# Mixture-of-experts encoder layer: last two turns interleaved, expert rows loaded behind the last weight, last expert's rows added by a selection product

## The edit

The last two turns: the second weight of the last turn but one is loaded between the two halves of the last turn's first weight, and TensorE does half of fc1 of the last turn, fc2 of the turn before, then the other half of fc1. The rows of all tokens are loaded on the weights' queue, behind the last weight, in four pieces of 2 MB that wait for all scatters but the last. The last turn's rows are not scattered: their places in `expert_rows` are filled with zeros in the first turns, and the rows are moved within the chip and multiplied with a matrix that has a row's gate in the column of its token. The other rows are weighed and added by matmuls of 32 columns, four side by side; the residual is added by a product with the identity, so that the whole sum lies in PSUM. The gates go through DRAM to come into the order of the rows: two stores in runs of 4 floats, one load of 2048 single floats, and one indirect gather. The last norm's chain is shortened and stores half tiles.

```diff
 # SP
-            with sp.Fori(1, n_it - 1) as it:
+            with sp.Fori(1, n_it - 2) as it:
                 load_w1(it + 1, sp.snap((it + 1) % E))
                 load_w2(it, sp.snap(it % E))
+            for k in range(PAIRS):
+                if k == PAIRS // 2:
+                    load_w2(n_it - 2, E - 2)
+                sp.wait_ge(w1_used, n_it * PAIRS + (k + 1 - 2 * PAIRS))
+                load_pair(E - 1, k)
             load_w2(n_it - 1, E - 1)
+            sp.wait_ge(last_zeroed, 16 * NB)
             for i in range(NT):
-                sp.wait_ge(out_ready, i + 1)
-                sp.dma_start(out_rows[P * i:P * (i + 1), :], X0v[:, i, :]).then_inc(out_stored, 16)
+                if i == 0:
+                    sp.wait_ge(y_stored, n_it * (16 * NB) - 16 * NB)
+                if i >= NT // 2:
+                    sp.wait_ge(w1_used, n_it * PAIRS + (i + 1 - PAIRS))
+                sp.dma_start(yg[:, NT * i:NT * (i + 1), :],
+                             y_rows[TOPK * P * i:TOPK * P * (i + 1), :].rearrange("(j p) n -> p j n", p=P)).then_inc(yg_landed[i], 16)
+            # then out_rows in halves of a tile
 # GpSimd
+            nc.gpsimd.tensor_copy(last_slot, slot_table[:, bass.ds(n_it * NB - NB, NB)]).then_inc(last_slots, 1)
+            for b in range(NB):
+                pool.indirect_dma_start(out=y_quarters, out_offset=bass.IndirectOffsetOnAxis(ap=last_slot[:, b:b + 1], axis=0),
+                                        in_=no_rows, in_offset=None, ...).then_inc(last_zeroed, 16)
             with pool.Fori(1, n_it - 2) as it:
                 gather(it + 2)
                 scatter(it)
+            pool.indirect_dma_start(out=last_gate, out_offset=None, in_=gate_of_row, ...).then_inc(last_gates, 16)
             scatter(n_it - 2)
             scatter(n_it - 1)
-            scatter(n_it)
-            for i in range(NT):
-                add_first(i)
 # ScalarE
+            act.dma_start(gates_dram.rearrange("(i p) k -> p i k", p=P), cut(gatew, 0, NT, TOPK)).then_inc(gates_stored, 16)
+            act.dma_start(main_dram.rearrange("(i p) k -> p i k", p=P), cut(main_gate, 0, NT, TOPK)).then_inc(gates_stored, 16)
+            # after E // 4 - 1 turns:
+            act.dma_start(main_rows.rearrange("p (j a) -> p j a", a=1),
+                          main_dram.rearrange("(j t) (k a) -> (t k) j a", t=TB, a=1), allow_slow_non_contiguous=True).then_inc(main_landed, 16)
-            act.wait_ge(y_stored, n_it * (16 * NB))
-            for i in range(NT):
-                act.dma_start(yg[:, i, 0:2], y_dram[P * i:P * (i + 1), 0:2]).then_inc(yg_front[i], 16)
-                act.dma_start(yg[:, i, 2:4], y_dram[P * i:P * (i + 1), 2:4]).then_inc(yg_back[i], 16)
+            act.wait_ge(y_ready, n_it + 1)
+            for g in range(2, CG):
+                for b in range(NB):
+                    act.activation(yL[TB * b:TB * (b + 1), g, :], yS[TB * g:TB * (g + 1), b, :], ACT.Copy).then_inc(late_moved, 1)
 # VectorE
-            for n in range(TOPK * NT):
-                nc.vector.tensor_scalar(gate_diag[:, n, :], ident[:], gw[:, i, k:k + 1], None, ALU.mult).then_inc(diags_ready, 1)
+            gates_of_late_rows()
...
+            late_selections()
+            spread_b2(n_it - 1)
+            take_y(n_it - 1)
             spread_b1(n_it)
             swiglu(n_it)
             turn_a(n_it, into=last_aT)
-            spread_b2(n_it - 1)
-            take_y(n_it - 1)
             spread_b2(n_it)
             take_y(n_it)
+            move_late_rows(0)
+            move_late_rows(1)
 # for each tile
+                dve.wait_ge(combined, i + 1)
                 for n in range(D // BANK):
-                    nc.vector.tensor_tensor(half, half, ps[:, 2 * i + n, :], ALU.add).then_inc(combined_read, 1)
-                    piece_statistics(NORM2 + i, n, half)
+                    piece_statistics(NORM2 + i, n, ps[:, b + n, :])
...
-                layer_norm_center(NORM2 + i, t)
+                step(nc.vector.scalar_tensor_tensor(out=X0v[:, i, :], in0=ps[:, b:b + 2, :].rearrange("p b n -> p (b n)"),
+                                                    scalar=stat[:, s0 + 12:s0 + 13], in1=gain[:], op0=ALU.subtract, op1=ALU.mult))
...
+                for n in range(D // BANK):
+                    t = X0v[:, i, BANK * n:BANK * (n + 1)]
+                    nc.vector.scalar_tensor_tensor(out=t, in0=t, scalar=y, in1=bias[:, BANK * n:BANK * (n + 1)], op0=ALU.mult, op1=ALU.add).then_inc(out_ready, 1)
 # TensorE
+            fc1_rows(n_it, last_blocks, 0)
+            fc1_rows(n_it, last_blocks, 2)
+            pe.wait_ge(aT_turned, n_it - 1)
+            pe.wait_ge(y_ready, n_it - 1)
+            fc2(n_it - 1, fore_blocks)
+            fc1_rows(n_it, last_blocks, 4)
+            fc1_rows(n_it, last_blocks, 6)
...
+            residual(2)
+            residual(0)
+            residual(1)
             fc2(n_it, last_blocks, acts=last_aT)
+            main_rows_of(0)
+            main_rows_of(1)
+            pe.wait_ge(late_moved, CG * NB)
+            late_rows(0)
+            late_rows(1)
+            residual(3)
+            main_rows_of(2)
+            late_rows(2)
+            main_rows_of(3)
+            late_rows(3)
```

More of the change, by code:

```diff
@@ L85, in build_program @@
     x1_quarters = x1_dram.rearrange("t (g n) -> (t g) n", g=CG)
+    gates_dram = nc.dram_tensor("gates", (S, TOPK), F32, kind="Internal").ap()
+    main_dram = nc.dram_tensor("main_gates", (S, TOPK), F32, kind="Internal").ap()
+    gate_of_row = gates_dram.rearrange("t (k a) -> (t k) a", a=1)
+    y_rows = y_dram.rearrange("t k n -> (t k) n")
     y_quarters = y_dram.rearrange("t k (g n) -> (t k g) n", g=CG)
@@ L261, in build_program @@
         yS = cut(rest, Y_AT, NB, YW)
-        gate_diag = place_oh
-        yg = big[:, 0:NT * TOPK * D].rearrange("p (i k n) -> p i k n", i=NT, k=TOPK)
+        QROWS = TB * TOPK
+        NQ = S // TB
+        assert QROWS == P and NQ * D <= W1_COLS and 2 * FF * KD == NT * 4 * FF
+        yg = cut(big, 0, NQ, D)
+        row_gate = cut(gate_area, 0, NQ, TB)
+        slot_gate = gate_area[:, 4 * S:5 * S]
+        yL = cut(rest, SPARE_AT + KF * CAP, CG, YW)
+        token_row = hn[:, 0:S]
+        no_rows = hn[:, S:S + YW]
+        fourth = hn[:, S + YW:S + YW + TB]
+        SMALL_AT = 16
+        main_gate, main_rows = (chan_rows[:, SMALL_AT + 16 * n:SMALL_AT + 16 * (n + 1)] for n in range(2))
+        last_slot = chan_rows[:, SMALL_AT + 32:SMALL_AT + 36].bitcast(U32)
+        last_rows_f, own_block = chan_rows[:, SMALL_AT + 36:SMALL_AT + 40], chan_rows[:, SMALL_AT + 40:SMALL_AT + 44]
+        last_row, last_int = (chan_rows[:, SMALL_AT + n:SMALL_AT + n + 1].bitcast(U32) for n in (44, 45))
+        last_token, last_gate, last_iter, own_row = (chan_rows[:, SMALL_AT + n:SMALL_AT + n + 1] for n in (46, 47, 48, 49))
+        last_round = chan_rows[:, SMALL_AT + 50:SMALL_AT + 51].bitcast(I32)
         ps = ctx.enter_context(nc.psum_tensor("ps", [P, 8, BANK], F32))
@@ L338, in build_program @@
         x1_scaled = sem("x1_scaled")
-        first_added = sem("first_added")
-        diags_ready = sem("diags_ready")
         combined = sem("combined")
-        combined_read = sem("combined_read")
         slots_read = sem("slots_read")
@@ L374, in build_program @@
         y_stored = sem("y_stored")
-        yg_front = [sem(f"yg_front{i}") for i in range(NT)]
-        yg_back = [sem(f"yg_back{i}") for i in range(NT)]
+        yg_landed = [sem(f"yg_landed{i}") for i in range(NT)]
+        gates_ready = sem("gates_ready")
+        gates_stored = sem("gates_stored")
+        main_landed = sem("main_landed")
+        late_consts = sem("late_consts")
+        last_slots = sem("last_slots")
+        last_rows = sem("last_rows")
+        last_zeroed = sem("last_zeroed")
+        last_gates = sem("last_gates")
+        late_moved = sem("late_moved")
+        row_gates = sem("row_gates")
+        slot_gates = sem("slot_gates")
         var2_ready = sem("var2_ready")
@@ L379, in build_program @@
         centred = sem("centred")
-        scaled = sem("scaled")
         ln2_landed = sem("ln2_landed")
@@ L404, in build_program @@
         S_AT = [(2, 0), (3, 0), (4, 0), (4, 256)]
+        SUM_AT = [0, 2, 6, 4]
         NORM0, NORM_H = 0, NT
@@ L522, in _ @@
             n_it = sp.snap(sp.value_load(more_iter[0:1, 0:1], min_val=0, max_val=(ROUNDS - 1) * E) + E)
-            with sp.Fori(1, n_it - 1) as it:
+            with sp.Fori(1, n_it - 2) as it:
                 load_w1(it + 1, sp.snap((it + 1) % E))
                 load_w2(it, sp.snap(it % E))
+            for k in range(PAIRS):
[3 more added lines that the diff above has]
+                load_pair(E - 1, k)
             load_w2(n_it - 1, E - 1)
+            sp.wait_ge(last_zeroed, 16 * NB)
             for i in range(NT):
-                sp.wait_ge(out_ready, i + 1)
-                sp.dma_start(out_rows[P * i:P * (i + 1), :], X0v[:, i, :]).then_inc(out_stored, 16)
```

(144 more changed lines are left out.)

## The computation

```
logits = xt @ w_router + b_router
top_val, top_idx = top_k(logits, 4);  gate = softmax(top_val)
for each expert e, for the rows routed to it:
    h = x_rows @ w_e1[e] + b_e1[e]                  # 1024 -> 2048
    a = clamped_swiglu(h)                           # 2048 -> 1024
    y_rows = a @ w_e2[e] + b_e2[e]                  # 1024 -> 1024
y[token] += y_rows * row_gate                       # 4 rows for each token
out = layer_norm(2 ** 0.25 * x + y, ln2_g, ln2_b)
```

## Baseline

| what | value |
|---|---|
| time, median of 3 runs | 1624.73 us (1623.63 to 1625.05) |
| the profiled execution's own time | 1620.66 us |
| its span | 1618.9 us |
| PE busy | 1438.6 us, 89% of the span |
| DVE busy | 606.3 us, 37% |
| POOL busy | 347.5 us, 21% |
| chain that ended last | PE 62%, DMA 31%, DVE 3% |
| read from HBM | 469.59 MB |

### Its profile

One profiled execution on the slowest core, in us unless ns is written; L12 is line 12 of the kernel. 1 busy time (PEld: TensorE's weight loads), 2 busy tenths in 40 slices (PEclk: granted clock), 3 DMA queues, 4 the chain that ended last, 5 costly groups with the idle time before them and its releaser, 6 DMA issues.

```text
span 1618.9 us, 28900 instructions
## 1 busy us (share of the span) xinstructions
PE 1438.6 (89%) x12008; PEld 637.6 (39%) x12009; DVE 606.3 (37%) x1049; ACT 141.2 (9%) x227; POOL 347.5 (21%) x390
## 2 busy tenths in 40 slices
PE   7999999999999988989987687897799999999745
PEld 6744444444444643333322222332233333344222
DVE  5034344210003645434434533443443354334326
ACT  4011322110000010000000000000000000000001
POOL 1060000000000022422322332332233233223225
PEclk9999999999999999999999999999999999999997
DMA  5522100163114389999999999999999999999946
GB/s 188 182 85 73 51 1 0 46 194 91 46 46 169 121 321 415 420 423 423 421 423 424 421 422 424 422 421 422 424 422 421 424 423 421 423 402 423 425 161 255
DMA packets 94327, 474.32 MB, mean 293 GB/s; under 512 B 15022, under 2 KB 60854, under 8 KB 68696
## 3 DMA queue, kind: packets, MB, share of 16 engines
q1 hardware_dynamic: 79520, 445.09, 68.1%
q0 software_dynamic: 12240, 16.86, 2.9%
q10 hardware_dynamic: 2536, 11.94, 1.9%
HBM read 469.59 MB, written 20.97 MB: 303 GB/s over the span
## 4 chain that ended last, share of the span: by engine, by line
PE 62%; DMA 31%; DVE 3%; issue 2%; ACT 1%; POOL 0%; SPq 0%; DVEq 0%; POOLq 0%; ACTq 0%
DMA big<-in_w_e 30%; PE ps L1554 19%; PE ps L1580 10%; PE ps L1407 7%; PE ps L1328 5%; PE ps L1437 3%; PE ps L1465 3%; PE ps L1289 3%; PE ps L1421 3%; PE ps L1415 1%; PE ps L1356 1%; PE ps L1374 1%; PE ps L1645 0%; DMA rest<-x_rows,P 0%; PE ps L1481 0%
## 5 line engine op out<-in xcount | busy, mean ns | idle before, releaser
L1554 PE MATMUL ps<-big,rest 128*32 128x512 f32 x5024 | 562.4, 597 | 90.2 <-DMA big<-in_w_e 83.5
L1554 PEld LDWEIGHTS ps<-big,rest 128*32 128x32 f32 x5024 | 159.3, 110 | 479.7 <-issue 478.8
L1580 PE MATMUL ps<-big,rest 128*32 128x256 f32 x5120 | 287.2, 380 | 36.5 <-DMA big<-in_w_e 31.6
L1580 PEld LDWEIGHTS ps<-big,rest 128*32 128x32 f32 x5120 | 166.3, 110 | 166.9 <-issue 43.4
L1164 DVE MEMSET stat<- 128x1 f32 x31 | 1.8, 59 | 490.7 <-PE ps L1554 490.7
L621 POOL DMA_INDIRECT rest<-x_rows,idx x124 | 151.4, 1221 | 58.3 <-issue 31.9
L633 POOL DMA_INDIRECT expert_rows<-rest,slot x128 | 126.6, 989 | 61.4 <-issue 33.2
L805 ACT ACTIVATE rest<-rest 128x1024 f32<-128x1024 f32 x32 | 33.9, 1060 | 919.3 <-DVE rest L1147 919.3
L617 POOL COPY idx<-P 128x4 uint32 (+1 forms) x31 | 5.8, 186 | 469.8 <-DVE rest L1165 461.4
L1328 PE MATMUL ps<-big,rest 128*128 128x512 f32 x192 | 82.8, 593 | 2.8 <-ACT big L683 2.8
L1165 DVE STREAM_TRANSPOSE rest<-rest 128x1024 f32<-128x1024 f32 x31 | 64.4, 2077 | 11.1 <-issue 11.1
(11 more groups left out here) (237 smaller groups left out, 1098.0 us busy)
## 6 DMA issues: line engine op xcount, KB each, us to landing
big<-in_w_e SPq DMA_DIRECT2D x189, 2048.0 KB, 25.4
rest<-in_w_in SPq DMA_DIRECT2D x14, 1024.0 KB, 5.2
big<-expert_rows ACTq DMA_DIRECT2D x8, 1024.0 KB, 11.9
gate_area<-in_w_in SPq DMA_DIRECT2D x8, 512.0 KB, 5.4
rest<-in_w_in SPq DMA_DIRECT2D x8, 512.0 KB, 4.6
big<-in_w_out SPq DMA_DIRECT2D x1, 4096.0 KB, 13.2
X<-in_x SPq DMA_DIRECT2D x4, 512.0 KB, 9.5
gate_area<-in_w_branch_mlstm SPq DMA_DIRECT2D x4, 512.0 KB, 6.4
```

Source lines behind the costliest of these rows:

```text
L1554: last = mm(ps[TB * g:TB * (g + 1), h0 + b, :], rows[:, k, b, :], w1, start=(k == 0), stop=(k == end))
L1580: last = mm(ps[TB * g:TB * (g + 1), 4 + b // 2, YW * (b % 2):YW * (b % 2 + 1)], acts[:, k, b, :], W2[:, k, YW * g:YW * (g + 1)], start=(fi ...
```

## Measured

Run time stayed within half a per cent, down by 0.26%.

The kernel after takes 1617.75 us (median of 19 runs, 1614.99 to 1621.04), the kernel before 1622.06 us in the 19 runs beside it. The ratio is 0.9974 (95% interval 0.9967 to 0.9981): faster by a quarter of a per cent, 4 us. The span of the profiled execution went from 1618.9 to 1615.0 us.

A forecast was written before the change was run, and what follows sets the result against it. The weight stream was taken to bound the kernel where the change acts, then a chain to the end. With 20 us gained at the end and 6 us lost to small packets, it predicted 1611 us, range 1599 to 1621.

The forecast's parts named there:

- 20 us gained at the end: After the last weights: the chain to the end sums to 1599 us, 20 us below the span of 1618.9.
- small packets: In the full weight stream: 2048 packets of 4 bytes, 1024 of 16 and 512 zero rows cost at most 14 us, 6 taken.
- The other packets (gate stores, zero rows): In the full stream: 1024 packets of 16 bytes and 512 zero rows of 1 KB, priced within the 6 us for packets.
- The end's chain: From the sixth weight piece near 1551 through fc2, selection product, four VectorE tiles and the store: end at 1599 us.
- the last quarter of fc1: Last turn: the sixth piece lands near 1551 and its matmuls take 3.64 us; forecast end 1554.7.
- the way to the turned activations: After the last fc1: takes 8.6 us, no longer covered by another turn's fc2.
- The last fc2: After the turned activations: two halves of 3.66 us each, 7.3 in all.
- From its end to VectorE's first tile: After the last fc2: bias addition, moves and one selection product, together about 6 us by estimate, reaching 1577.
- The four tiles: VectorE's final work: 4.8 us a tile remain of 7.45, four tiles 19 us.
- the store: At the very end, after VectorE: 3.1 us.
- The row loads: Behind the last weight: six more pieces of 4.8 us land by 1580, before VectorE wants the last tile, so hidden.
- The interleaving of the last turns: Last two turns: the sixth piece becomes the last quarter of fc1, still landing near 1551, with the following 8.6 us uncovered.

## Afterwards

### Why the prediction was too optimistic: the fetch of the gates held a bias load back, and the end gained less

The main cause of the measured outcome, a gain of only 4 us, is that the fetch of the gates in 2048 packets of 4 bytes stands ahead of a bias load on ScalarE's DMA queue. It takes back 10 us of the 14 that the new end gains: with the stores and the fetch alone added to the kernel before, the time rose from 1622.4 to 1632.8 us, and with the same packets spread over 16 turns the changed kernel took 1611.7 instead of 1617.8.

The prediction was 1611 us, from 20 us gained at the end and 6 us lost to small packets. The runs give 14 and 10, a net gain of 4 us instead of 14. In numbers 4 of the 10 us between come from the packets, whose 6 us were taken for a mechanism that cost next to nothing, and 6 from the end, whose chain was right and whose terms were too short. A time near the forecast would not have confirmed its sum: with the fetch in long packets the kernel took 1609.7 us, with nearly nothing lost in the stream and 12.6 us gained at the end. Point by point:

- **The small packets: the step that failed.** The prediction priced them as time of the DMA engines, by the 61 ns of a packet of the indirect queue, at most 14 us, 6 taken. Their engine time is much less. From 806 to 860 us, beginning as the fetch was issued, the queues of the kernel after show (packets, MB, share of 16 engines; q1 carries the weights, q10 ScalarE's loads):

```profile
q1 hardware_dynamic: 1479, 21.51, 94.8%
...
q10 hardware_dynamic: 1408, 0.01, 1.5%
```

1.5% of 16 engines' 54 us by 1408 packets is 9 ns each, 1.2 us an engine for all 2048. What costs is the order: the engines take one packet of each queue in turn. From 860 to 870 us, with the fetch under way all the time, the counts are equal:

```profile
q1 hardware_dynamic: 289, 4.21, 99.5%
q10 hardware_dynamic: 289, 0.00, 1.6%
```

A weight packet occupies an engine for 0.55 us (94.8% by 1479). With 128 small packets an engine that makes some 70 us by estimate; VectorE had the bias 80 us after the fetch was issued. The Trainium skill, "DMA: Bandwidth & Descriptors", section "Queues, rings and completion order", says that each engine round-robins between its queues packet by packet; the counts of this trace agree. The prediction did not follow the dependence behind it, from the bias to VectorE, from VectorE to TensorE, from TensorE to the place for the next weight: TensorE stood for 25.4 us. The weights under way covered the first 20 us or so of the wait; then the stream ran at 0.55 of its time for 20 us, and 10 us stayed lost.
- **The other packets (gate stores, zero rows) cost nothing that lasted.** They delayed turn 3 by 11.9 us, TensorE standing 7.7 for VectorE (14.8 us in the kernel before with the stores and without the zero rows), but the engines of the DMA stayed at 1.01 there, and by turn 9 the kernel with the fetch in long packets was level with the one before. The 512 zero rows, counted as added, take the place of the 512 rows of the scatter that fell away: the indirect queue has 12,272 packets instead of 12,240.
- **The end's chain was the right one, its size was not: 14 us gained instead of 20.** With the stream's 10.1 us taken off, the last quarter of fc1 ended at 1555.7 (forecast 1554.7) and the way to the turned activations took 8.5 us (8.6). The last fc2 took 10.9 us from 1574.38 instead of 7.3, 3.05 of it a stop in its second half for which the trace names no releaser. From its end to VectorE's first tile it was 7.0 instead of about 6, with eight copies on ScalarE (3.47 us) as the longest part. The four tiles took 20.3 instead of 19, the store 2.5 instead of 3.1. Together they put the end 5.8 us behind the forecast one. The fc2, mis-sized by 3.6 us, is the largest of these terms.
- **The row loads are hidden, as forecast, but not for the reason given.** The prediction let them follow the last weight; they wait 14.6 us for the last scatter but one. They arrive just in time: TensorE waits 0.37 us for the second tile's rows.
- **The interleaving of the last turns, on which the forecast chain was built, gives nothing measurable.** With the last two turns in the old order the kernel took 1618.2 us against 1617.8, since the last fc2 then ends 7 us earlier and the row loads go out 2.7 us later. So the gain at the end is left to what replaced the last scatter, the loads after it and the longer norm; no run takes these apart.

What stopped the last fc2 for 3.05 us is open. It also stopped in the kernels that fetch the gates in long packets and in 16 loads (2.49 and 3.03 us), and not with the old order of the last turns. In the trace of the kernel after a packet of the instruction queue falls into that time, but no run isolates it.

### What to carry to other kernels

The price of this transfer on a shared queue was what stood behind it, not its bytes and not its engine time: before adding a fetch of many small packets, look for the next small load on the same queue, who waits for it, and how many weight packets are interleaved. Such a fetch can be split over the turns (1611.7 us here) or made in long runs (1609.7 us with 64 bytes a packet; it gives another order of the gates and so another sum, so it shows the price and is no replacement as it stands). And when a delay in a full stream is priced, ask whether the stream runs dry: here a TensorE wait of 7.7 us that the transfers under way covered had come back six turns later, and of one of 25.4 us, which they did not cover, 10 us stayed to the end.

### What the runs showed of the hardware

A packet of 4 bytes took only 9 ns of a DMA engine, and yet the fetch of 8 KB in 2048 of them kept the load behind it waiting, so that its data was used 80 us after the fetch was issued. Packets of the two queues alternated, 289 to 289 in 10 us, and those of the other queue were 14.5 KB. Issuing the bias load behind the fetch took ScalarE's queue 12.32 us instead of 0.51 (16.27 with the stores and the fetch alone in the kernel before); that the queue was full is likely but not shown. It held up nothing on ScalarE itself, whose next activation waited for VectorE until 890.33. While TensorE stood for 25 us the granted clock fell to 0.50, the lower level of 1.2 GHz; here are two stretches of the kernel after, with the clock ahead of the DMA share:

```profile
880.00:885.00 5.00, 0.00 (x0) 0.00 (x0) 0.00 (x0) 0.00 (x0) 0.00 (x0) 0.50 1.03 432
...
895.00:900.00 5.00, 5.00 (x40) 1.30 (x36) 3.97 (x7) 0.00 (x0) 2.74 (x4) 0.75 0.27 73
```

In the second the matmuls are already under way again and the clock is coming back to 1.00, which it has from 900 us on. That cost little beside the stand itself: the 128 matmuls of this fc1 took 16.63 us, where four groups of 32 at full clock take 3.64 each, 14.6 together.
